# Projection weights in quarters of 8 contraction tiles by 256 columns

## The diff under test

Each slot of the ring now holds 8 contraction tiles by 256 columns where it held 4 tiles by 512 columns; the bytes are the same. A load and a release are named by a half of the contraction and a half of the columns. A slot is released after 8 contraction tiles. A chunk waits for both column halves of its first 8 tiles before its first product. In token-major chunks each product of 512 moving columns becomes two of 256 with the same stationary tile. `small` takes two loads in place of four. The list that would change the order of releases is empty.

```diff
-        W = RW[:, :].rearrange("p (s k n) -> p s k n", s=4, k=4)
+        W = RW[:, :].rearrange("p (s k n) -> p s k n", s=4, k=8)
...
+        FAST_X, FAST_OUT = [], []
+        FAST = FAST_X + FAST_OUT
+        def quarters(c):
+            kind, kk = chunks[c][0], chunks[c][4]
+            return [(h, n) for h in range(kk // 8) for n in range(1 if kind == "small" else 2)]
+        def releases(c):
+            return [(1, 1), (0, 1), (0, 0), (1, 0)] if c in FAST else quarters(c)
...
+        slots_in_turn = [0, 1, 2, 3]
         for c, ch in enumerate(chunks):
-            for q in range(ch[4] // 4):
-                n = len(loads)
-                landed[n % 4] += 32 if ch[0] == "small" else 16
-                load_of[c, q] = (n % 4, landed[n % 4])
+            for q in quarters(c):
+                s = slots_in_turn[len(loads)]
+                landed[s] += 32 if ch[0] in ("small", "out2") else 16
+                load_of[c, q] = (s, landed[s])
                 loads.append((c, q))
+            for q in releases(c):
+                release_of[c, q] = len(slots_in_turn) - 3
+                slots_in_turn.append(load_of[c, q][0])
+        last_release = [max(release_of[x] for x in loads if load_of[x][0] == s) for s in range(4)]
...
-                    at = 4 * ((q + 2) % 4) if kind == "out" else 4 * ((q + 1) % 2) if kind == "out2" else 4 * q
-                    sp.dma_start(W[:, n % 4, :, :], rows[:, at:at + 4, col:col + 512]).then_inc(w_landed[n % 4], 16)
+                    at = 8 * (1 - h) if kind == "out" else 8 * h
+                    sp.dma_start(W[:, s, :, :], rows[:, at:at + 8, col + 256 * half:col + 256 * half + 256]).then_inc(w_landed[s], 16)
...
-            last_in = [max(m for m in range(len(loads)) if m % 4 == s) for s in range(4)]
-            sp.wait_ge(slot_free, max(last_in[0:2]) + 1)
+            sp.wait_ge(slot_free, max(last_release[0:2]))
             expert_piece(6)
             expert_piece(7)
-            sp.wait_ge(slot_free, max(last_in[2:4]) + 1)
+            sp.wait_ge(slot_free, max(last_release[2:4]))
             expert_piece(8)
             expert_piece(9)
... (project)
-                    s, count = load_of[c, kt // 4]
-                    if kt % 4 == 0:
-                        pe.wait_ge(w_landed[s], count)
+                    if k == 0:
+                        for q in quarters(c):
+                            if q[0] == h:
+                                s, count = load_of[c, q]
+                                pe.wait_ge(w_landed[s], count)
...
-                            ins = nc.tensor.matmul(banks[j][:, 0:width], act[:, ka, j * P:(j + 1) * P], W[:, s, kt % 4, 0:width],
-                                                   start=kt == 0, stop=kt == kk - 1)
+                            for n in range(2):
+                                ins = nc.tensor.matmul(banks[j][:, 256 * n:256 * n + 256], act[:, ka, j * P:(j + 1) * P], quarter(c, (h, n))[:, k, :],
+                                                       start=kt == 0 and n == 0, stop=kt == kk - 1, skip_group_check=True)
+                                if k == 7 and j == 3 and (n == 0 or kt < kk - 1):
+                                    ins.then_inc(slot_free, 1)
... (project_tiles)
-                        if j == 0 and kt % 4 == 0:
-                            pe.wait_ge(w_landed[s], count)
-                        ins = nc.tensor.matmul(bk[:, :], act[:, ka, j * P:(j + 1) * P], W[:, s, kt % 4, :],
-                                               start=kt == 0, stop=kt == kk - 1)
-                        if j == 3 and kt % 4 == 3 and kt < kk - 1:
-                            ins.then_inc(slot_free, 1)
+                        for n in range(2):
+                            if j == 0 and k == 0:
+                                s, count = load_of[c, (h, n)]
+                                pe.wait_ge(w_landed[s], count)
+                            ins = nc.tensor.matmul(bk[:, 256 * n:256 * n + 256], act[:, ka, j * P:(j + 1) * P], quarter(c, (h, n))[:, k, :],
+                                                   start=kt == 0 and n == 0, stop=kt == kk - 1, skip_group_check=True)
+                            if j == 3 and k == 7 and (n == 0 or kt < kk - 1):
+                                ins.then_inc(slot_free, 1)
```

More of the change, by code:

```diff
@@ L341, in program, with quarter @@
             first.setdefault(ch[0], n)
-        loads, load_of = [], {}
+        FAST_X, FAST_OUT = [], []
[5 more added lines that the diff above has]
+            return [(1, 1), (0, 1), (0, 0), (1, 0)] if c in FAST else quarters(c)
+        loads, load_of, release_of = [], {}, {}
         landed = [0, 0, 0, 0]
+        slots_in_turn = [0, 1, 2, 3]
         for c, ch in enumerate(chunks):
-            for q in range(ch[4] // 4):
-                n = len(loads)
-                landed[n % 4] += 32 if ch[0] == "small" else 16
-                load_of[c, q] = (n % 4, landed[n % 4])
+            for q in quarters(c):
+                s = slots_in_turn[len(loads)]
+                landed[s] += 32 if ch[0] in ("small", "out2") else 16
+                load_of[c, q] = (s, landed[s])
                 loads.append((c, q))
+            for q in releases(c):
+                release_of[c, q] = len(slots_in_turn) - 3
+                slots_in_turn.append(load_of[c, q][0])
+        last_release = [max(release_of[x] for x in loads if load_of[x][0] == s) for s in range(4)]
+        def quarter(c, q):
+            return W[:, load_of[c, q][0], :, :]
         use, times = {}, [0] * 8
@@ L613, in _ @@
                 kind, w, col, width, kk, _ = chunks[c]
+                h, half = q
+                s, _ = load_of[c, q]
                 if n >= 4:
@@ L621, in _ @@
                 if kind == "small":
-                    sp.dma_start(W[:, n % 4, :, 0:80], rows[:, 4 * q:4 * q + 4, C_KI:C_KI + 80]).then_inc(w_landed[n % 4], 16)
-                    sp.dma_start(W[:, n % 4, :, 80:96], rows[:, 4 * q:4 * q + 4, C_DT:C_DT + 16]).then_inc(w_landed[n % 4], 16)
-                else:
-                    at = 4 * ((q + 2) % 4) if kind == "out" else 4 * ((q + 1) % 2) if kind == "out2" else 4 * q
-                    sp.dma_start(W[:, n % 4, :, :], rows[:, at:at + 4, col:col + 512]).then_inc(w_landed[n % 4], 16)
+                    sp.dma_start(W[:, s, :, 0:80], rows[:, 8 * h:8 * h + 8, C_KI:C_KI + 80]).then_inc(w_landed[s], 16)
+                    sp.dma_start(W[:, s, :, 80:96], rows[:, 8 * h:8 * h + 8, C_DT:C_DT + 16]).then_inc(w_landed[s], 16)
+                elif kind == "out2":
+                    for part in range(2):
+                        at = 4 * (1 - part)
+                        sp.dma_start(W[:, s, 4 * part:4 * part + 4, :], rows[:, at:at + 4, col + 256 * half:col + 256 * half + 256]).then_inc(w_landed[s], 16)
+                else:
+                    at = 8 * (1 - h) if kind == "out" else 8 * h
+                    sp.dma_start(W[:, s, :, :], rows[:, at:at + 8, col + 256 * half:col + 256 * half + 256]).then_inc(w_landed[s], 16)
                 n += 1
-                if (c, q) == (first["out2"] + 1, 1):
+                if (c, q) == (first["out2"] + 1, (0, 1)):
                     filled(sp, ("P", first["ua"], 3))
@@ L632, in _ @@
                         expert_piece(m)
-                if (c, q) == (first["out2"] + 2, 1):
+                if (c, q) == (first["out2"] + 2, (0, 1)):
                     sp.wait_ge(sem("spatial_ready"), 1)
@@ L977, in project @@
                     ka = (kt + 8) % KD if kind == "out" else kt
+                    h, k = divmod(kt, 8)
                     if kind == "out" and kt == 8:
@@ L990, in project @@
                             banks.append(claim(key))
-                        if token_major:
-                            ins = nc.tensor.matmul(banks[j][:, 0:width], act[:, ka, j * P:(j + 1) * P], W[:, s, kt % 4, 0:width],
+                        if kind == "small":
+                            ins = nc.tensor.matmul(banks[j][:, 0:width], act[:, ka, j * P:(j + 1) * P], quarter(c, (h, 0))[:, k, 0:width],
                                                    start=kt == 0, stop=kt == kk - 1)
+                            if k == 7 and j == 3 and kt < kk - 1:
+                                ins.then_inc(slot_free, 1)
+                        elif token_major:
+                            for n in range(2):
[3 more added lines that the diff above has]
+                                    ins.then_inc(slot_free, 1)
                         else:
-                            ins = nc.tensor.matmul(banks[j][:, :], W[:, s, kt % 4, j * P:(j + 1) * P], act[:, kt, :],
+                            ins = nc.tensor.matmul(banks[j][:, :], quarter(c, (h, j // 2))[:, k, (j % 2) * P:(j % 2 + 1) * P], act[:, kt, :],
                                                    start=kt == 0, stop=kt == kk - 1)
+                            if k == 7 and j % 2 and kt < kk - 1:
+                                ins.then_inc(slot_free, 1)
```

(4 more changed lines are left out.)

## The computation

```python
# first block
proj = x @ w_in[0]                       # (512, 2048) @ (2048, 6752)
o = concat([dsa_attention(...) * silu(z_attn), ssd_mixer(...)])
h = layer_norm(ALPHA * x + o @ w_out[0]) # (512, 2048) @ (2048, 2048)
# second block
h2 = rms_norm(h) * (1 + scale1) + shift1
proj2 = h2 @ w_in_2[0]                   # (512, 2048) @ (2048, 2560)
y = concat([gmlp(...), stick_breaking_attention(...)])
h = h + gate1 * (y @ w_out_2[0])         # (512, 1024) @ (1024, 2048)
h = h + gate2 * moe(rms_norm(h) * (1 + scale2) + shift2)   # 32 experts, top 2
```

## The kernel as it stood

| what | value |
|---|---|
| time, median of 3 runs | 2128.82 us (2128.32 to 2129.06) |
| profiled execution: span | 2125.6 us |
| PE busy | 1975.7 us (93%), 7670 records |
| PE busy, 900 to 1000 us | 99.39 of 100 us |
| PE busy, 1200 to 1300 us | 99.39 of 100 us |
| DMA share, 200 to 300 us | 0.61 at 201 GB/s |
| DMA share, 1600 to 1700 us | 1.01 at 397 GB/s |
| granted TensorE clock, 0 to 1100 us | 1.00 of full speed |

### One profiled run, no edit

The page is one execution under the profiler, slowest core; times in us unless marked ns, Lnnn a source line. Parts: engine busy times, 40 slices in busy tenths (PEclk is TensorE's granted clock), DMA queues, the critical chain, the costliest instruction groups (busy, mean ns, idle before and its releaser), DMA issues.

```text
span 2125.6 us, 19433 instructions
## 1 busy us (share of the span) xinstructions
PE 1975.7 (93%) x7670; PEld 1014.4 (48%) x7670; DVE 819.2 (39%) x1379; ACT 313.7 (15%) x604; POOL 174.0 (8%) x190
## 2 busy tenths in 40 slices
PE   6999999999999999999999999999968989788776
PEld 3444545544444455444444445554445545444443
DVE  0374737443268254445260101333244323222222
ACT  0011111130220132100051012321120000000000
POOL 0010022100000000001000000000001211111111
PEclk9999999999999999999999999999988999999999
DMA  6575645325114542857321221125169999999996
GB/s 243 184 284 202 230 146 200 109 94 203 60 56 145 196 152 106 330 204 289 136 79 55 84 80 60 40 79 203 70 264 371 408 400 398 405 402 397 410 415 248
DMA packets 116408, 448.11 MB, mean 211 GB/s; under 512 B 20918, under 2 KB 21276, under 8 KB 77020
## 3 DMA queue, kind: packets, MB, share of 16 engines
q1 hardware_dynamic: 86460, 303.83, 37.2%
q0 software_dynamic: 24288, 118.32, 16.1%
q10 hardware_dynamic: 5568, 24.69, 3.0%
HBM read 440.42 MB, written 26.28 MB: 220 GB/s over the span
## 4 chain that ended last, share of the span: by engine, by line
PE 79%; DMA 14%; SPq 4%; issue 1%; ACT 1%; DVE 1%; ACTq 0%; POOL 0%; DVEq 0%; POOLq 0%
PE bank L992 41%; PE bank L995 16%; PE bank L1023 7%; DMA RM<-in_w_up 6%; PE bank L1193 5%; DMA RW<-in_w_up 4%; SPq L609 4%; PE bank L814 3%; PE bank L1204 2%; DMA RX<-in_w_up 2%; DMA RH<-in_w_up 1%; PE bank L860 1%; PE bank L887 1%; PE bank L1105 1%; PE bank L847 1%
## 5 line engine op out<-in xcount | busy, mean ns | idle before, releaser
L992 PE MATMUL bank<-RW,RX 128*128 128x512 f32 (+1 forms) x1536 | 631.0, 567 | 5.5 <-ACT RA L1265 3.0
L992 PEld LDWEIGHTS bank<-RW,RX 128*128 128x128 f32 x1536 | 278.5, 190 | 328.7 <-issue 327.2
L995 PE MATMUL bank<-RX,RW 128*128 128x512 f32 x768 | 337.8, 593 | 1.6 <-ACT RA L1265 1.3
L1695 DVE SCALAR_TENSOR_TENSOR RG<-RG,ccol 128x2048 f32<-128x2048 f32 x90 | 212.5, 2361 | 119.3 <-DMA RG<-in_w_mod 113.9
L992 PE MATMUL bank<-RW,RM 128*128 128x512 f32 x576 | 249.9, 593 | 1.5 <-PE bank L992 1.2
L995 PEld LDWEIGHTS bank<-RX,RW 128*128 128x128 f32 x768 | 143.6, 190 | 168.5 <-issue 166.9
L992 PEld LDWEIGHTS bank<-RW,RM 128*128 128x128 f32 x576 | 108.4, 190 | 137.9 <-issue 137.2
L2410 DVE TENSOR_TENSOR RA<-RA,bank 128x128 f32<-128x128 f32 x34 | 9.8, 287 | 305.4 <-ACT RA L1655 305.3
L1265 ACT ACTIVATE RA<-bank 128x512 f32<-128x512 f32 (+3 forms) x167 | 83.1, 537 | 299.6 <-PE bank L814 82.5
L732 POOL DMA_DIRECT2D RG<-in_w_mod x96 | 51.5, 536 | 882.0 <-DVE RG L1695 528.1
L1193 PE MATMUL bank<-RX,RG 128*64 128x256 f32 x768 | 93.5, 401 | 28.9 <-DMA RX<-in_w_up 26.1
(11 more groups left out here) (258 smaller groups left out, 1607.5 us busy)
## 6 DMA issues: line engine op xcount, KB each, us to landing
RG<-in_w_mod POOLq DMA_DIRECT2D x96, 1024.0 KB, 5.2
RW<-in_w_in SPq DMA_DIRECT2D x72, 1024.0 KB, 5.0
RW<-in_w_out SPq DMA_DIRECT2D x24, 1024.0 KB, 5.3
RX<-in_w_gate SPq DMA_DIRECT2D x22, 1024.0 KB, 28.5
RX<-in_w_up SPq DMA_DIRECT2D x22, 1024.0 KB, 28.8
RG<-in_w_down SPq DMA_DIRECT2D x22, 1024.0 KB
RW<-in_w_gate SPq DMA_DIRECT2D x22, 1024.0 KB, 29.2
RW<-in_w_up SPq DMA_DIRECT2D x22, 1024.0 KB, 29.5
```

Source lines behind the costliest of these rows:

```text
L992: ins = nc.tensor.matmul(banks[j][:, 0:width], act[:, ka, j * P:(j + 1) * P], W[:, s, kt % 4, 0:width], start=kt == 0, stop=kt == kk - 1)
L995: ins = nc.tensor.matmul(banks[j][:, :], W[:, s, kt % 4, j * P:(j + 1) * P], act[:, kt, :], start=kt == 0, stop=kt == kk - 1)
L1695: st.do(v.scalar_tensor_tensor(out=dst, in0=x, scalar=sc, in1=y, op0=op0, op1=op1), s, n)
```

## Forecast, written ahead of the run

Up to the experts TensorE was taken to bound the kernel, so its losses in the projections reach the end. Split, start, ring and later expert loads sum as 3 + 6 + 2 + 1 = 12 us, or 2141 us, range 2132 to 2152 us.

## On the chip

Change in run time: +0.89%.

The changed kernel takes 2146.78 us (median of 4 runs, 2146.62 to 2149.07), the kernel before 2128.57 us in the runs beside it. The ratio is 1.0089, with a 95% interval from 1.0075 to 1.0103: 18 us slower. The profiled executions span 2144.8 us and 2125.6 us, 19.2 us apart.

The account below looks back on a forecast made before the run.

Parts of the forecast that it names:

- the start: Before the first projection product: it now waits for the second load and starts between 22 and 28 us; 6 us lost.
- The split of the products: In the projections: 2304 added records cost some 1 to 2 ns each beyond their columns, about 3 us in all.
- The ring: Where token tiles are outer: two transfers need about the 7 us left; 2 us lost at two or three such places.
- The expert pieces: Loads for the second expert: they start one chunk later, where DMA has room; 1 us lost.

## Review

### Why the prediction was right, and where its terms were off

**Direction and bound: right.** The forecast was 2141 us, with 2132 to 2152 us as its range and 12 us as its sum; measured were 2146.8 us and 18 us. About half of the loss arises at the start, where the first product waits for a second weight load. The ground of the forecast held: TensorE bounds everything up to the experts, the change shortens no wait, and what TensorE loses reaches the end.

**Main cause: the start, forecast at 6 us, measured at 9.4 us.** Each chunk now needs both column halves of its first eight contraction tiles, so the first product needs two loads. The second is issued only after x has landed, at 15 us, behind 735 KB of constants and beside two modulation transfers of 1 MB; the first product starts at 27.70 us instead of 19.56. That is 8.1 us of the 9.4; the rest is the pace of the first records, below. Three runs show the cause. With nothing but that wait added to the kernel before, with its 2 KB rows, the first product started at 28.14 us and the time was 2141.7 us, 12.3 us more. With the second load issued ahead of the wait for x in the changed kernel, it started at 19.69 us and the time fell from 2146.8 to 2137.8 us. With the order of the expert loads mended as well, of which more below, the time was 2134.6 us. The forecast took a start between 22 and 28 us and a loss in the middle of that; the upper end was right. The DMA engines were full over those 12 us (a share of 1.01 at 411 GB/s from 20 to 25 us). The median landing time of 5.0 us, from which the lower end was taken, is that of all loads up to 1500 us, and the DMA engines are less busy in later stretches (a share of 0.61 from 200 to 300 us). The smaller rows are not the main cause: with rows of 2 KB the first product started 12.0 us after x had landed, with rows of 1 KB 12.8 us, so they can account for 0.8 us of it.

The other 1.3 us of the 9.4 were not in the forecast at all: after 9.12 us of standing still TensorE's first eight records took 5.15 us, against 3.90 before. The weight loads of the changed kernel show the pace (start us, length us, engine, instruction, idle before):

```profile
28.69 0.33 PEld L1034 LDWEIGHTS bank<-RX,RW 128*128 128x128 f32 x1 [0.52 <-issue]
29.55 0.33 PEld L1034 LDWEIGHTS bank<-RX,RW 128*128 128x128 f32 x1 [0.52 <-issue]
30.40 0.33 PEld L1034 LDWEIGHTS bank<-RX,RW 128*128 128x128 f32 x1 [0.52 <-issue]
30.98 0.19 PEld L1034 LDWEIGHTS bank<-RX,RW 128*128 128x128 f32 x1 [0.24 <-issue]
31.41 0.19 PEld L1034 LDWEIGHTS bank<-RX,RW 128*128 128x128 f32 x1 [0.24 <-issue]
```

They come 0.86 us apart, then 0.43 us: half the pace, then the full one, as between 1.2 and 2.4 GHz. The granted clock of 25 to 30 us is 1.00 in this profile, so that column doesn't show it. In the kernel before with only the wait added, where the first eight records took 6.50 us at the same half pace, it does (the last three figures are granted clock, DMA share, GB/s):

```profile
25.00:30.00 5.00, 1.86 (x3) 0.86 (x4) 0.00 (x0) 0.00 (x0) 0.00 (x0) 0.50 1.03 397
```

The Trainium skill, "TensorE: Matmul & The Clock Gate", section "What's actually happening", says that the array's clock is 1.2 GHz after idling and 2.4 GHz once it has been kept busy. The pace of the rows agrees in both executions, and the granted-clock column in one of them. How long the half pace lasts varies: with the same program up to there, the changed kernel with only the order of the expert loads mended took 6.32 us for those records in place of 5.15.

**The split of the products: forecast at 3 us, measured at 5.3 to 5.6.** The mechanism was right: the weight loads stay hidden and each added record costs a little beyond its columns. The size, 1 to 2 ns, was taken from eight-record groups timed to 0.01 us; with only the split put into the kernel before, the projections took 5.3 us longer, 2.3 ns for each of 2304 records, and the kernel took 2133.8 us (4.4 us more). Without 22 us near 1110 us, where the granted clock fell to 0.76 before and to 0.71 with the split, it is 5.6 us and 2.5 ns. The Trainium skill, the same page, section "Wait — 56ns, not 53.3ns?", gives about 2.5 ns per matmul beyond its columns at the full clock. The trace agrees: the 14.05 us of 64 records of 256 columns against the 13.97 us of 32 of 512 make it 2.5 ns. By that figure the term would have been an estimated 5.8 us.

**The ring: forecast at 2 us, measured at 0.2 to 0.4.** I had expected waits where token tiles are the outer loop, since two 1 MB loads take about the 7 us that are left. The mechanism is there, and the loads are nearly in time. In the changed kernel the first such chunk is 0.2 us slower than with the split alone, and no matrix product is seen to wait. In each of the three kernels made from it, TensorE waits once, half-way through the first token tile; with the second load issued early it reads

```profile
1058.71 1.56 PE L1064 MATMUL bank<-RW,RM 128*128 128x256 f32 x6 [0.25 <-DMA RW<-in_w_out]
```

and costs 0.4 us over the split alone. Over all projections the changed kernel loses 5.1 us and the split alone 5.3 us; without the 22 us near 1110 us, in which the changed kernel's clock stayed at 1.00, it is 5.9 and 5.6 us.

**The expert pieces: forecast at 1 us, measured at 3.4.** The prediction saw that the last chunk lands in the slots that are waited for first (the chunk of 96 columns takes two loads fewer), and that two transfers leave one chunk later. What failed is that "this falls where DMA has room". The transfers left at 1580 us with four others, the DMA engines ran at a share of 0.99 to 1.01 from 1580 to 1610 us, and the gather of the first expert's rows, on which TensorE waits, came behind them: 11.3 us instead of 7.8. With the two pieces of the slots that are freed earlier issued first, the gather took 8.4 us and the time fell by 2.8 us, to 2144.0 us.

The misses hardly cancelled. In the spans the start cost 3.4 us more than forecast, the expert pieces 2.4 us and the experts behind them 1.2 us, for which nothing had been set down. Only within the projections was there luck: the split came out above its term and the ring below it, so that together they cost 5.1 us of 5 forecast. The range held because it reached 11 us above the forecast, and the time came out 5.8 us above it.

### What to carry to other kernels

When a tile of a prefetch ring changes its shape, look first at the first use: how many transfers the first product now needs, and what each of them waits for before it is issued. A transfer off the critical path can still lengthen a small one on the path that is issued behind it, here by 3.5 us; look at the DMA share over the stretch into which it moves, not at the mean. And a change in the number of loads turns the order of the slots, so look again at everything that takes over a slot at the end. When two traces are compared to a few tenths of a us, look first whether the granted clock fell in one of them.

### What the runs showed of the hardware that was not expected

- Halving the length of the weight rows from 2 KB to 1 KB raised the packets from 116408 to 165642. From x's landing to the first product that needs two loads it is 12.0 us with 2 KB rows and 12.7 to 12.8 us with 1 KB. But x itself landed at 14.93 to 15.15 us in the four profiled kernels with 1 KB rows and at 16.11 to 16.18 us in the three with 2 KB, so the first product came no later (27.70 and 27.82 against 28.14 us). Why x lands earlier is not shown. SyncE's issue of three loads took 8.97 and 8.92 us instead of 1.87 to 2.07, and TensorE shows no wait for what SyncE issues behind them.
- One more 1 MB transfer beside x at the start hardly made x later: with 1 KB rows it landed at 15.08 and 15.15 us with two loads ahead of it, and at 14.93 and 15.10 with one.
- TensorE's half pace after an idle start varies between executions of the same early program: with the second load issued early the first eight records took 5.49 us in one kernel and 3.67 us in the other, after waits of 0.89 and 1.14 us. With the second load issued behind x they took 5.15 and 6.32 us, after waits of 9.12 and 9.07 us. The granted clock reads 1.00 in all four, and 0.50 in the kernel that took 6.50 us.
- The granted clock also fell in the middle of the projections, behind short waits of TensorE for VectorE and ScalarE, in four of the seven traces. In three of them it read 0.76, 0.71 and 0.66 for 5 us, where it was 1.00 in the changed kernel. At 0.66 a token tile of 64 records took 15.37 us instead of 13.98.
